# The last tap of a gated convolution moves from VectorE to ScalarE

**Profile.** The page is one execution under the profiler, slowest core; times in us unless marked ns, Lnnn a source line. Parts: engine busy times, 40 slices in busy tenths (PEclk is TensorE's granted clock), DMA queues, the critical chain, the costliest instruction groups (busy, mean ns, idle before and its releaser), DMA issues.

```text
span 2503.4 us, 41813 instructions
## 1 busy us (share of the span) xinstructions
PE 2342.4 (94%) x16852; PEld 1885.2 (75%) x16852; DVE 1226.9 (49%) x1525; ACT 596.8 (24%) x1201; POOL 1287.2 (51%) x833
## 2 busy tenths in 40 slices
PE   3889899889999999988999999999899998999999
PEld 2676788758888877766788888787787876888887
DVE  8676543466333353566653434518136565633433
ACT  5552333332111022145211101100114451210100
POOL 1554000046666665555466666666555544666665
PEclk9999899999999999999999999999999998999999
DMA  2221000112222222201123222222321111223222
GB/s 107 66 78 34 1 3 3 69 60 94 100 93 100 93 100 71 89 27 35 51 93 101 92 101 92 93 95 99 110 92 51 43 35 54 98 93 101 92 101 84
DMA packets 50158, 187.30 MB, mean 75 GB/s; under 512 B 5584, under 2 KB 5712, under 8 KB 49520
## 3 DMA queue, kind: packets, MB, share of 16 engines
q1 hardware_dynamic: 49536, 182.35, 21.2%
q10 hardware_dynamic: 496, 3.12, 0.3%
HBM read 183.28 MB, written 2.10 MB: 74 GB/s over the span
## 4 chain that ended last, share of the span: by engine, by line
PE 81%; DVE 13%; issue 3%; ACT 2%; POOL 1%; DMA 0%; ACTq 0%; DVEq 0%; POOLq 0%
PE ps L591 22%; PE ps L593 22%; PE ps L592 22%; PE ps L1073 2%; PE ps L1088 2%; PE ps L603 2%; PE ps L763 1%; PE ps L1054 1%; PE ps L773 1%; DVE ssq L1686 1%; PE ps L771 1%; PE ps L1055 1%; DVE HL L1846 1%; PE ps L754 1%; PE ps L681 1%
## 5 line engine op out<-in xcount | busy, mean ns | idle before, releaser
L425 POOL TENSOR_TENSOR wlo<-raw,whi 128x1024 fp32r<-128x1024 f32 (+1 forms) x351 | 824.8, 2350 | 26.4
L418 POOL TENSOR_SCALAR whi<-raw 128x1024 fp32r<-128x1024 f32 x334 | 360.8, 1080 | 848.6 <-PE ps L593 783.0
L591 PE MATMUL ps<-HH,whi 128*128 128x512 f32 x1312 | 527.9, 402 | 5.9 <-DVE HL L1846 5.7
L593 PE MATMUL ps<-HH,wlo 128*128 128x512 f32 x1312 | 513.5, 391 | 0.0
L592 PE MATMUL ps<-HL,whi 128*128 128x512 f32 x1312 | 513.4, 391 | 0.0
L591 PE MATMUL ps<-hidH,whi 128*128 128x512 f32 x768 | 298.8, 389 | 0.0
L592 PE MATMUL ps<-hidL,whi 128*128 128x512 f32 x768 | 298.8, 389 | 0.0
L593 PE MATMUL ps<-hidH,wlo 128*128 128x512 f32 x768 | 298.8, 389 | 0.0
L591 PEld LDWEIGHTS ps<-HH,whi 128*128 128x128 f32 x1312 | 247.6, 189 | 66.6 <-DVE HL L1846 10.1
L592 PEld LDWEIGHTS ps<-HL,whi 128*128 128x128 f32 x1312 | 247.9, 189 | 52.9 <-issue 4.4
L593 PEld LDWEIGHTS ps<-HH,wlo 128*128 128x128 f32 x1312 | 247.8, 189 | 52.6
(11 more groups left out here) (414 smaller groups left out, 3631.5 us busy)
## 6 DMA issues: line engine op xcount, KB each, us to landing
raw<-stream SPq DMA_DIRECT2D x334, 512.0 KB, 3.2
X<-xT SPq DMA_DIRECT2D x2, 1024.0 KB, 6.2
X<-xT SPq DMA_DIRECT2D x1, 2048.0 KB, 7.6
CW<-cmpw ACTq DMA_DIRECT2D x1, 2048.0 KB, 7.4
out<-X SPq DMA_DIRECT2D x4, 512.0 KB, 2.6
cst<-consts SPq DMA_DIRECT2D x1, 511.5 KB, 8.0
c2f<-consts ACTq DMA_DIRECT2D x1, 466.0 KB, 3.4
c2s<-consts ACTq DMA_DIRECT2D x1, 466.0 KB, 4.3
```

Of the source, the lines that this page charges most:

```text
L418: pool.tensor_scalar(whi[:, s, :, :], raw[:, j, :].rearrange("p (k m) -> p k m", k=DT), 1.0, 0.0, ALU.mult, ALU.add)\
L425: return pool.tensor_tensor(wlo[:, s, a:z, :], raw[:, j, a * P:z * P].rearrange("p (k m) -> p k m", k=z - a), whi[:, s, a:z, :].bitcast(F3 ...
L591: pe.matmul(acc, whi[:, s, k, :], hi, start=start, stop=False)
L593: return pe.matmul(acc, wlo[:, s, k, :], hi, start=False, stop=stop)
```

**Old kernel.**

| what | before |
|---|---|
| median of three runs | 2510.55 us (2509.71 to 2510.78) |
| profiled execution, its own time | 2505.35 us |
| span of that execution | 2503.4 us |
| TensorE busy | 2342.4 us (94%) |
| VectorE busy | 1226.9 us (49%) |
| ScalarE busy | 596.8 us (24%) |
| GpSimd busy | 1287.2 us (51%) |
| mean granted TensorE clock | 0.973 |
| chain that ended last | PE 81%, DVE 13%, issue 3%, ACT 2%, POOL 1% |

**Computes.**

```python
proj = xn @ w_in
(q, ..., conv_b, conv_c, conv_x, gate_a, gate_b) = jnp.split(proj, SPLIT_POINTS, axis=-1)
...
u = conv_c * conv_x
y = lax.conv_general_dilated(u, conv_w[:, None, :], window_strides=(1,),
                             padding=[(CONV_K - 1, 0)], ...,       # CONV_K = 3, causal
                             feature_group_count=CONV_WIDTH)       # one filter for each channel
z = conv_b * y
mixed = (jax.nn.sigmoid(gate_a) * (o_nsa @ w_branch_a)
         + jax.nn.sigmoid(gate_b) * (z @ w_branch_b))
```

**Patch.** ScalarE writes the product of `CU` and the last tap into `CC`, and VectorE no longer does. ScalarE makes the first four tiles ahead of its loop of `ZH` copies, and each of the other four in front of the `ZH` copy of the tile four earlier. VectorE waits for that product and adds the other two taps as before. A counter `last_tap` is added; it goes on from an existing semaphore.

```diff
+("last_tap", "z_new", 56)
@@ ScalarE
             norm_root(4)
+            def last_tap(e):
+                act.wait_ge(*count("conv_x", e + 1))
+                mark(act.activation(CC[:, e, :], CU[:, e, :], ACT.Copy, scale=vcol("conv", 16 + e)), "last_tap")
+
+            for e in range(4):
+                last_tap(e)
             for i in range(DT):
+                if i + 4 < DT:
+                    last_tap(i + 4)
                 act.wait_ge(S("zf"), i + 1)
                 mark(act.activation(ZH[:, i, :], tmp[i % 2][:, :], ACT.Copy), "z_hi")
@@ VectorE
             for e in range(DT):
-                link(dve.tensor_scalar(CC[:, e, :], CU[:, e, :], vcol("conv", 16 + e), None, ALU.mult))
+                dve.wait_ge(*count("last_tap", e + 1))
                 link(dve.scalar_tensor_tensor(CC[:, e, 1:T], CU[:, e, 0:T - 1], vcol("conv", 8 + e), CC[:, e, 1:T], ALU.mult, ALU.add))
                 link(dve.scalar_tensor_tensor(CC[:, e, 2:T], CU[:, e, 0:T - 2], vcol("conv", e), CC[:, e, 2:T], ALU.mult, ALU.add))
                 link(dve.tensor_tensor(CC[:, e, :], CC[:, e, :], rstd[:, :], ALU.mult))
```

More of the change, by code:

```diff
@@ L344, in build @@
                                    ("stack_clear", "bt", 8), ("rb_copy", "rkv_done", 14), ("scan", "h_ready", 8), ("bo_lo", "lo_split", 1), ("level_turn", "lora_up", 15), ("rb_ready", "p2_read", 0), ("p_new_a", "y1_read", 0), ("k2_b", "y1_read", 8), ("na_slope", "u_new_a", 8), ("kc_b", "kk_raw", 8),
-                                   ("na_pos", "bo_row", 1), ("fa_consts", "rec_done", 1)):
+                                   ("na_pos", "bo_row", 1), ("fa_consts", "rec_done", 1), ("last_tap", "z_new", 56)):
             shared[name] = first, value
```

**Predicted.** TensorE bounds the kernel, but here VectorE's convolution loop makes it wait 10.1 us. From 2510.55 us, a 5.5 us gain, with nothing from copies or clock, gave 2505.0 us, range 2500.0 to 2509.5.

**Effect.** Run time stayed within half a per cent, down by 0.47%.

| what | before | after |
|---|---|---|
| median of the runs | 2508.47 us | 2497.47 us |
| ratio, with its 95% interval | | 0.9953 (0.9939 to 0.9966) |
| span of the profiled execution | 2503.4 us | 2491.8 us |
| mean granted TensorE clock | 0.973 | 0.975 |

The account below looks back on a forecast made before the run.

Parts of the forecast that it names:

- VectorE's loop and not TensorE sets the time in this stretch: In VectorE's convolution loop: about 7.9 us a tile against TensorE's 5.4, so TensorE idles 10.1 us, the most to regain before clock effects.
- the loop is long because VectorE stands still while GpSimd splits weights: VectorE's SBUF operations in the convolution loop stall during GpSimd's weight splits, costing some 3 us of 7.9 a tile.
- the next operation would stand behind the split in place of the removed one: In VectorE's loop, where a removed operation stood behind a split, the one after it would now stall there.
- about 10 us, the sum of the removed durations, would not come back: The eight operations' full durations in VectorE's loop, about 10 us, would not all be regained; at least 4 us would.
- the gain in the loop would be 5.5 us: The gain taken from shortening VectorE's convolution loop by eight operations: 5.5 us.
- The forecast's rule that stalls shrink in the same proportion as the own time: In VectorE's loop, split stalls shrink in proportion to the rest: 4 us times 7.9/4.9, or 6.5 us.
- following the operations: Tracing VectorE's loop operations through the splits gave 5 to 8 us gain, 1.5 us where both stay in step.
- the low end: The forecast took 5.5 us, against 6.5 us by proportion and 5 to 8 us by following operations through the splits.
- the clock after the shorter wait would fall as before and give nothing back: Matmuls behind TensorE's shortened wait would still run at the low clock, since a 2.0 us wait already halved their pace.
- ScalarE's copies cost nothing: ScalarE has over 6 us idle in each tile; its copies of about 0.65 us run ahead of need.
- The rival: VectorE stays in step with splits, gaining nothing; ScalarE's copies delay ZH copies 5.2 us: 2515.7 us. Slower by over 0.2%: 0.04.

**Why the gain was twice what was predicted.**

The main cause of the measured 11.0 us is this: taking eight operations out of VectorE's convolution loop shortened it by 10.2 us, from 63.6 to 53.4 us, and this all but removed TensorE's wait ahead of the next product (10.1 to 0.4 us) together with the half pace of the matmuls behind it (2.3 us). With an unused operation of the same kind put back into the changed kernel, the wait was 10.2 us again and the gain was gone (ratio 1.0003, 0.9991 to 1.0015). With ScalarE left out and VectorE itself making the product ahead of the loop, the gain was there (0.9962, 0.9945 to 0.998).

Point by point:

- That VectorE's loop and not TensorE sets the time in this stretch: right. The loop's length and TensorE's wait move together: 63.6 and 10.1 us before, 58.4 and 5.4 with the change made for four of the eight tiles, 53.4 and 0.4 with the whole change.
- That the loop is long because VectorE stands still while GpSimd splits weights: right. In the kernel before with eleven blocks' splits cut to 8 columns each, which leaves most of their weights unsplit and the output wrong, and with all of VectorE's work kept, no operation stalled, the tiles in the middle took 5.44 us, TensorE's own pace, and TensorE no longer waited. The ratio was 0.9937 (0.9915 to 0.9959), which can't be told apart from the 0.9953 of the change. The Trainium skill, page "SBUF — State Buffer", section "Who interferes with whom", says that a VectorE instruction with two SBUF inputs contends with a GpSimd instruction that reads SBUF, one with at most one SBUF input outside the two-port modes doesn't, and whichever issues first holds the shared ports for its whole length. The traces agree: in the loop, operations that read one input from PSUM took 0.67 to 0.69 us in every tile, and those on SBUF up to 2.88 us. The scaling by one tap reads a single tensor in SBUF and stood still too, for up to 2.62 us in all; that fits only if it ran in a two-port mode, and no run shows its mode. Taps that started 0.08 us or more ahead of a split in the changed kernel ran through in 0.75 us, while GpSimd's operation took up to 1.58 us in place of 1.05; one that started 0.03 us ahead in the kernel before still took 1.61 us, so the recorded starts don't decide the closest cases.
- That the next operation would stand behind the split in place of the removed one: right. An unused operation reading PSUM, put in that place of the changed kernel, never stalled itself and yet lengthened the loop by 10.1 us; putting back one like the removed one lengthened it by 10.2 us.
- That therefore about 10 us, the sum of the removed durations, would not come back, and the gain in the loop would be 5.5 us: wrong, and this is the main step that failed. The term was mis-sized: it measured 10.2 us, 4.1 us of the operations' own time (forecast: 4) and 6.1 us of stalls (taken as 1.5). In the traces two things go with the fall of the stalls from 25.1 to 19.0 us; no run separates their shares. The shorter loop meets ten splits where it met eleven. And VectorE's second tap now came ahead of a split in five of the eight tiles, by 0.08 to 0.66 us; in four of them GpSimd then waited for VectorE, which costs nothing there. These five tiles took 5.7 or 5.8 us, the other three 7.5 to 9.0. How close this is shows in a further operation of 0.11 us, gap included, put in each tile: it lengthened the loop by 4.8 us, in one trace. The forecast's rule that stalls shrink in the same proportion as the own time gave 6.5 us, and following the operations 5 to 8 us; the measured 10.2 us is above both, so the choice of the low end was only part of the miss. That 10.2 us is near the 10.7 us that the removed operations had lasted is no proof that their stalls simply went away with them: the PSUM operation brought back as much without a stall of its own.
- That the clock after the shorter wait would fall as before and give nothing back: wrong. It would have been nearly right for the forecast wait: with the change made for four tiles only, TensorE waited 5.4 us and the first seven matmuls again started some 0.43 us apart, at a granted clock of 0.50, the 1.2 GHz level, which still gave back 0.8 us. But the wait fell to 0.4 us, and behind that the matmuls kept 0.23 us, at a granted clock of 1.00, the 2.4 GHz level. That was worth 2.3 us.
- That ScalarE's copies cost nothing: right. They took 0.72 us each, where 0.65 was forecast, and five of the eight ran before the loop.

So the mechanism was right and its size wrong twice, the second time as a consequence of the first. The rival, eight copies in the way of what VectorE waits for, did not occur: VectorE waited 0.70 us for each rounded copy, as before. Was the phase between the two engines luck? The traces speak against it. A split started 0.36 or 0.37 us ahead of the loop before and after the change alike. With the removed operation put back, every tile took what it took before to within 0.02 us; with VectorE making the product ahead of the loop, all tiles but the first took what they took with the change to within 0.05 us. Still, only one execution of each kernel was traced, and how the others went is open.

**What to carry to other kernels.**

When an operation is taken from an engine that stalls behind another's periodic work, don't count its own undisturbed time as the likely gain, nor its stalled duration as fixed to it: count the engine's time in the loop and how often it will meet the other, and give a range that holds both cases, near ties won and near ties lost. Before giving a loop's work to another engine, look for idle time of the same engine ahead of the loop; here it did as well. And if what remains of a TensorE wait may come near zero, add the half pace behind the wait to the upper end of the gain.

**What the hardware showed beyond that.**

Two engines that hold each other up, one of them with periodic work, can lock in step: with a further operation in the loop, stalling or not, two tiles in the middle took 16.3 us, three of the 5.44 us periods in which GpSimd splits a weight block (1713.28 to 1729.60 us in the kernel before; 1716.68 to 1733.00 us in the changed kernel with an unused operation in each tile that reads PSUM and never stalls). Without such an operation a tile took 5.7 us, a little over one period, until after three such tiles the tap came too late and two tiles of 7.5 and 8.2 us followed. So the tiles of such a loop change by about 2 us at a time, and an operation of 0.06 us (0.11 us with its gap) was enough for that in the trace.
